# Gate and up panels with a 512-column moving operand, and the halves of their sums added outside TensorE

**Profile.** One profiled execution on the slowest core, in us unless ns is written; L12 is line 12 of the kernel. 1 busy time (PEld: TensorE's weight loads), 2 busy tenths in 40 slices (PEclk: granted clock), 3 DMA queues, 4 the chain that ended last, 5 costly groups with the idle time before them and its releaser, 6 DMA issues.

```text
span 1428.0 us, 21371 instructions
## 1 busy us (share of the span) xinstructions
PE 1369.0 (96%) x8444; PEld 1224.0 (86%) x8444; DVE 993.1 (70%) x1653; ACT 777.6 (54%) x1265; POOL 359.2 (25%) x210
## 2 busy tenths in 40 slices
PE   7999998999999997899799999999999999999997
PEld 6898888999978776899799999888888888888885
DVE  5676677888868648589865765766766666666666
ACT  5455745444655554354479998444445444445453
POOL 1530000000052104597722221122222222222222
PEclk9999999999999999999999999999999999999998
DMA  7653257889878424457555445566665666665665
GB/s 240 175 152 91 89 175 261 269 268 314 310 244 283 139 104 147 150 168 210 171 157 155 150 150 151 194 218 206 208 204 193 216 219 208 207 204 194 217 217 182
DMA packets 190323, 278.81 MB, mean 195 GB/s; under 512 B 9184, under 2 KB 120544, under 8 KB 189968
## 3 DMA queue, kind: packets, MB, share of 16 engines
q1 hardware_dynamic: 184640, 266.19, 57.5%
q10 hardware_dynamic: 5184, 10.02, 1.8%
q0 software_dynamic: 400, 1.25, 0.3%
HBM read 266.41 MB, written 11.01 MB: 194 GB/s over the span
## 4 chain that ended last, share of the span: by engine, by line
PE 79%; DVE 10%; ACT 4%; DMA 4%; issue 3%; POOL 1%; SPq 0%; DVEq 0%; ACTq 0%
PE bank L700 17%; PE bank L638 14%; PE bank L705 9%; PE bank L665 8%; PE bank L643 7%; PE bank L611 6%; PE bank L670 4%; PE bank L973 4%; PE bank L615 3%; DVE sb_lo L1388 2%; ACT sb_hi L1007 1%; PE bank L890 1%; DMA sb_raw<-w_in 1%; PE bank L909 1%; PE bank L787 1%
## 5 line engine op out<-in xcount | busy, mean ns | idle before, releaser
L1388 DVE TENSOR_TENSOR sb_lo<-sb_raw,sb_hi 128x1024 fp32r<-128x1024 f32 (+2 forms) x312 | 435.2, 1411 | 188.3 <-ACT sb_hi L1007 186.1
L1007 ACT ACTIVATE sb_hi<-sb_raw 128x1024 fp32r<-128x1024 f32 (+2 forms) x427 | 439.8, 1046 | 228.8 <-DMA sb_raw<-w_in 49.1
L1990 POOL TENSOR_TENSOR sb_lo<-sb_raw,sb_hi 128x1024 fp32r<-128x1024 f32 x116 | 284.7, 2461 | 723.7 <-ACT sb_hi L1007 723.6
L638 PE MATMUL bank<-sb_act,sb_hi 128*128 128x256 f32 x2240 | 299.6, 287 | 5.0 <-ACT sb_hi L1007 4.3
L638 PEld LDWEIGHTS bank<-sb_act,sb_hi 128*128 128x128 f32 x2240 | 281.9, 194 | 6.3 <-ACT sb_hi L1007 4.5
L700 PE MATMUL bank<-sb_hi,sb_hid_hi 128*128 128x512 f32 x600 | 234.1, 390 | 0.0
L700 PE MATMUL bank<-sb_hi,sb_hid_lo 128*128 128x512 f32 x600 | 234.1, 390 | 0.0
L705 PE MATMUL bank<-sb_lo,sb_hid_hi 128*128 128x512 f32 x600 | 161.3, 390 | 2.4 <-DVE sb_lo L1388 2.0
L643 PE MATMUL bank<-sb_act,sb_lo 128*128 128x256 f32 x1120 | 158.0, 284 | 5.1 <-POOL sb_lo L1990 4.4
L643 PEld LDWEIGHTS bank<-sb_act,sb_lo 128*128 128x128 f32 x1120 | 144.7, 192 | 6.1 <-POOL sb_lo L1990 5.3
L705 PEld LDWEIGHTS bank<-sb_lo,sb_hid_hi 128*128 128x128 f32 x600 | 112.4, 188 | 26.6 <-DVE sb_lo L1388 2.4
(11 more groups left out here) (328 smaller groups left out, 1589.0 us busy)
## 6 DMA issues: line engine op xcount, KB each, us to landing
sb_raw<-peer_uT SPq DMA_DIRECT2D x128, 512.0 KB, 3.9
sb_raw<-peer_v SPq DMA_DIRECT2D x128, 512.0 KB, 4.7
sb_raw<-w_in SPq DMA_DIRECT2D x52, 512.0 KB, 4.5
sb_ada_w<-ada_wT SPq DMA_DIRECT2D x48, 512.0 KB, 6.1
sb_raw<-w_gate SPq DMA_DIRECT2D x22, 512.0 KB, 4.4
sb_raw<-w_up SPq DMA_DIRECT2D x22, 512.0 KB, 4.6
sb_raw<-w_down SPq DMA_DIRECT2D x22, 512.0 KB, 4.4
sb_raw<-w_out SPq DMA_DIRECT2D x16, 512.0 KB, 4.4
```

Source lines behind the costliest of these rows:

```text
L638: e.matmul(bank[:, j * T:(j + 1) * T], hi[:, k, j * P:(j + 1) * P], part[:, k0 + k, :], start=i == first_i and j == 0 and k == 0 and part ...
L1007: e.activation(flat_of(i, "hi"), flat_of(i, "raw"), ACT.Copy).then_inc(hi_done[i % R], 1)
L1388: e.tensor_tensor(flat_of(i, "lo"), flat_of(i, "raw"), flat_of(i, "hi").bitcast(F32), ALU.subtract).then_inc(lo_done[i % R], 1)
L1990: e.tensor_tensor(flat_of(i, "lo"), flat_of(i, "raw"), flat_of(i, "hi").bitcast(F32), ALU.subtract).then_inc(lo_done[i % R], 1)
```

**Old kernel.**

- time, median of 3 (lowest to highest): 1430.89 us (1429.68 to 1432.53)
- time of the profiled execution: 1429.83 us
- its span in the profile: 1428.0 us
- PE busy (matmuls): 1369.0 us, 96%
- VectorE busy: 993.1 us, 70%
- ScalarE busy: 777.6 us, 54%
- GpSimd busy: 359.2 us, 25%
- chain that ended last, by engine: PE 79%, DVE 10%, ACT 4%, DMA 4%

**Task.**

```python
x = x + jnp.einsum('bsd,de->bse', merged, w_out[l])
hn = rmsnorm(x, norm_ffn_g[l])
hid = jax.nn.silu(jnp.einsum('bsd,df->bsf', hn, w_ffn_gate[l])) * jnp.einsum('bsd,df->bsf', hn, w_ffn_up[l])
x = x + jnp.einsum('bsf,fd->bsd', hid, w_ffn_down[l])
```

**Patch.**

`split_panel` takes the place of `feature_panel` for the gate and up panels. A weight tile of 128x128 was loaded twice, once for the rounded tokens and once for their remainders, each a matmul of 256 columns onto the same 256 columns of PSUM. Now one matmul moves both as 512 columns, so that the products with the rounded tokens and those with the remainders lie in two halves of a bank; a panel takes two banks instead of one. ScalarE copies the half of the remainders to SBUF, VectorE adds it to the other half. For the gate panel SiLU then follows on SBUF in place; for the up panel the sum is written to PSUM, and the product follows in two halves.

```diff
+            def split_panel(key, ready):
+
+                bank = [take(key, j) for j in range(2)]
...
+                    for j in range(2):
+                        for k in range(kb):
+                            pe.wait_ge(*ready[k0 + k])
+                            e.matmul(bank[j][:, :].rearrange("p (w t) -> p w t", w=2), hi[:, k, j * P:(j + 1) * P], act_both[:, k0 + k],
+                                     start=first and k == 0, stop=False, skip_group_check=True)
+                    pe.wait_ge(*lo_of(i))
+                    for j in range(2):
+                        for k in range(kb):
+                            ins = e.matmul(bank[j][:, 0:T], lo[:, k, j * P:(j + 1) * P], act_T.hi[:, k0 + k, :],
+                                           start=False, stop=last and k == kb - 1, skip_group_check=True)
+                        if last:
+                            ins.then_inc(*fills(key, j))
...
-                        whole(feature_panel((name, u), act_T, hn))
+                        whole(split_panel((name, u), hn))
...
-                    act.wait_ge(*full(("w_gate", u)))
-                    e.activation(hid_raw[i], by_chunk(psum(("w_gate", u))[:, :]), ACT.Silu).then_inc(*gives(("w_gate", u)))
+                    for j in range(2):
+                        act.wait_ge(*full(("w_gate", u), j))
+                        e.activation(hid_raw[i][:, j, :], psum(("w_gate", u), j)[:, T:2 * T], ACT.Copy).then_inc(*left_out.inc("w_gate", u, j))
+                    for j in range(2):
+                        act.wait_ge(*freed(("w_gate", u), j))
+                    e.activation(hid_raw[i], hid_raw[i], ACT.Silu).then_inc(*opened_gate.inc(u))
...
                     hi_until(("w_up", u))
-                    act.wait_ge(*freed(("w_up", u)))
+                    for j in range(2):
+                        act.wait_ge(*full(("w_up", u), j))
+                        if u:
+                            act.wait_ge(*up_whole.at(u - 1, j))
+                        e.activation(up_left[:, j, :], psum(("w_up", u), j)[:, T:2 * T], ACT.Copy).then_inc(*left_out.inc("w_up", u, j))
+                    for j in range(2):
+                        act.wait_ge(*freed(("w_up", u), j))
                     e.activation(hid_pair[i].hi, hid_raw[i], ACT.Copy).then_inc(*hid_hi.inc("ffn", u))
...
                     lo_until(("w_gate", u))
+                    for j in range(2):
+                        h = hid_raw[i][:, j, :]
+                        dve.wait_ge(*left_out.at("w_gate", u, j))
+                        e.tensor_tensor(h, psum(("w_gate", u), j)[:, 0:T], h, ALU.add).then_inc(*gives(("w_gate", u), j))
                     take_ada("w_gate", u)
...
                     lo_until(("w_up", u))
-                    dve.wait_ge(*full(("w_up", u)))
-                    dve.wait_ge(*freed(("w_gate", u)))
-                    e.tensor_tensor(hid_raw[i], by_chunk(psum(("w_up", u))[:, :]), hid_raw[i], ALU.mult).then_inc(*gives(("w_up", u)))
+                    for j in range(2):
+                        bank = psum(("w_up", u), j)[:, 0:T]
+                        dve.wait_ge(*left_out.at("w_up", u, j))
+                        e.tensor_tensor(bank, bank, up_left[:, j, :], ALU.add).then_inc(*up_whole.inc(u, j))
+                    for j in range(2):
+                        h = hid_raw[i][:, j, :]
+                        dve.wait_ge(*up_whole.at(u, j))
+                        dve.wait_ge(*opened_gate.at(u))
+                        e.tensor_tensor(h, psum(("w_up", u), j)[:, 0:T], h, ALU.mult).then_inc(*gives(("w_up", u), j))
                     hid_left(("ffn", u), i)
```

More of the change, by code:

```diff
@@ L92 @@
     ctx_hi=8192, ctx_lo=10240, zx=12288, zc=16384, q_T=18432, k_T=19456, kc_T=20480, attn=21504, pooled_T=22528,
-    mix_hi=0, mix_lo=2048, g1row=5120, g2row=30720, band=6144, pool_w=23552, shifted=28480,
+    mix_hi=0, mix_lo=2048, g1row=5120, g2row=30720, up_left=4096, band=6144, pool_w=23552, shifted=28480,
     s=0, cand=4096, pq_T=8192, eq=12288, s_work=14336, cand_work=14848, v12=18432, i12=18944, i12f=19456, abf=19968, keys_T=20480,
@@ L397, in build @@
         gate_open = Events(sem("gate_open"))
+        left_out = Events(sem("left_out"), [(name, u, j) for u in range(N_FFN) for name in ("w_gate", "w_up") for j in range(2)])
+        up_whole = Events(sem("up_whole"), [(u, j) for u in range(N_FFN) for j in range(2)])
+        opened_gate = Events(sem("opened_gate"), [(u,) for u in range(N_FFN)])
         unit_gelu = Events(sem("unit_gelu"), [(u,) for u in UNIT_ORDER if u >= EARLY])
@@ L456, in build @@
         first_half = {(s, t): stat_col() for s in ("ffn", "mid", "peer", "end") for t in range(NT)}
-        shifted = place("shifted", 1024)
+        shifted, up_left = place("shifted", 1024), by_chunk(place("up_left", 512))
         mid_g, ctx_junk = shifted, token_buf("ctx_junk", D)
@@ L680, in unit_panel @@
                     give(key, j)
+            def split_panel(key, ready):
+                bank = [take(key, j) for j in range(2)]
+                k0 = 0
+                for i in span[key]:
+                    hi, lo, kb = cut_of(i, "hi"), cut_of(i, "lo"), plan[i].kc
+                    first, last = i == span[key][0], i == span[key][-1]
+                    pe.wait_ge(*hi_of(i))
+                    for j in range(2):
[10 more added lines that the diff above has]
+                            ins.then_inc(*fills(key, j))
+                    k0 += kb
+                    if not last:
+                        ins.then_inc(*frees(i))
+                        yield
+                release[span[key][-1]] = [full(key, 1)]
+                for j in range(2):
+                    give(key, j)
             def whole(steps):
```

**After the run.** Run time went up by 0.54%.

The change made the kernel slower: 1437.63 us (median of 4 runs, 1435.43 to 1440.14) against 1431.29 us; the ratio is 1.0054, with a 95% interval of 1.0038 to 1.0071. The profiled execution took 1435.43 us, with a span of 1433.6 us.

The account below looks back on a forecast made before the run. TensorE was taken to set the pace; 4.8 us off it less about 2.2 us for VectorE's work at the end gave 2.6 us gained: 1428.3 us, between 1425.0 and 1433.5, chances 0.44 faster, 0.38 the same, 0.18 slower.

Parts of the forecast that it names:

- The change takes 4.8 us off TensorE at most: Gate and up panels on TensorE: 44 blocks, each 2.77 us in place of 2.88 us, save at most 4.8 us.
- Each half costs about 0.4 us, some 1.7 us a unit: VectorE's added work: four additions of 256 columns and a product in two halves, 0.4 us a half, 1.7 us a unit.
- In the first ten units VectorE just keeps up, and about 2.2 us of its added work lies on the path at the end: VectorE rises to about 152 of 162 us over ten units and keeps up; in the last units about 2.2 us is lost.
- The sum: Whole change: 4.8 us saved on TensorE less about 2.2 us for the end, so 2.6 us gained.
- Four rotating banks suffice for two-bank panels: PSUM banks of the gate and up panels: four rotating banks were held to be enough; no cost was put on them.
- The strongest way to the other side: VectorE, near full in every unit, falls behind; late remainders stall TensorE some 0.7 us a unit: 1434 us; chance of slower 0.18.

**Why the prediction was wrong.**

The prediction was 1428.3 us, 2.6 us faster; measured were 1437.63 us, 0.54% slower, outside the range.

The main cause: in the last units of the feed-forward part (8 to 10, counted from 0) VectorE, not TensorE, sets the pace. There the change's four additions a unit lengthen the path, and the time that TensorE saves is worth nothing. On VectorE unit 9 took 21.5 us in place of 19.0 us and unit 10 19.3 us in place of 17.1 us. With 7/8 of the row reductions of these units left out, so that VectorE has room, the same change (with the additions moved up in one unit) took 1426.23 us, and the kernel without the change 1427.90 us: the loss is gone, and whether 1.7 us are gained is not clear of the noise. Without that room the changed kernel took 1437.70 us. With the change left out of these three units alone the kernel took 1429.18 us, the time of before (ratio 0.9995, interval 0.9983 to 1.0007).

Step by step:

1. "The change takes 4.8 us off TensorE at most": right. A unit fell from 16.98 to 16.61 us on TensorE, 0.37 us, which would be 4.1 us over eleven units.

2. "Each half costs about 0.4 us, some 1.7 us a unit": about right. The additions took 417 and 425 ns each; as neighbours overlap, VectorE was busy 13.8 us more in the part (159.07 us before, 172.88 us after), which is 1.3 us a unit. The Trainium skill, page "VectorE: DVE Perf Modes", section on the TRN2 errata, gives (N+151)/0.96 ns for a float32 addition of N columns, by which 256 columns would take an estimated 424 ns; the traces agree.

3. "In the first ten units VectorE just keeps up, and about 2.2 us of its added work lies on the path at the end": this step failed, on two counts. The load was taken as an average up to 386 us (135.49 of 166 us busy), which hid unit 9, where the context's modulation and normalization come on top: VectorE had 16.7 us of work there and 18.3 us after the change. The remainders of the products of units 7 to 10, each the end of its unit on VectorE, followed each other in 18.4, 19.0 and 17.1 us in the kernel before, while TensorE needs 16.98 us a unit, or 18.7 us in unit 9 with its transpositions. Before, the blocks that VectorE had worked ahead absorbed that, just enough: TensorE waited 2.6 us. After, they followed in 18.0, 21.5 and 19.3 us, together 58.8 us in place of 54.5 us, and these 4.3 us are the 4.2 us by which the first matmul of the next panel came later, counted from the first gate matmul (191.9 to 196.1 us). The sum had 1.7 us for the last unit and some 0.5 us for the one before; they lost 2.3 and 2.4 us. VectorE was not busy without a break in the three units (47.1 us before, 51.6 us after). Part of its waiting was for weight blocks, some of whose transfers were queued behind VectorE's own row reductions.

4. The other count in that step: the 4.8 us saved on TensorE were added in full. A lead that TensorE has won by unit 8 (2.7 us) is lost if VectorE arrives no earlier. It didn't: its remainder of unit 7 started 127.7 us after the first gate matmul before and 127.6 us after. The change puts copies and additions between a panel and its remainder: in unit 1 the remainder came 27.8 us after the first gate matmul in place of 25.3 us, and what the following units gained only made up for that by unit 7. The sum should have been taken for the engine that ends last in each stage, not as savings of one less additions on another.

5. "Four rotating banks suffice for two-bank panels": wrong. In the one unit where the context's transpositions take two of the four, the up panel waited 4.8 us for the gate panel's banks. The granted clock in the 3.26 us after that wait was 0.55, so mostly the lower level of 1.2 GHz, and eight matmuls of 512 columns took those 3.26 us in place of 1.84 us. The Trainium skill, page "TensorE: Matmul & The Clock Gate", section "What's actually happening", says that the clock is held low by default and released by activity, and the trace agrees. But taking this wait away gave nothing back, since VectorE's pace lay right behind it: with the additions moved up in that unit the wait was gone, the unit still took 21.0 us on VectorE and the time stayed at 1437.70 us, and with the change left out of that unit it stayed at 1437.62 us. By itself it is enough for a loss: with the change in that unit and in no other the kernel took 1436.21 us, against 1430.63 us before on the same chip.

6. The strongest way to the other side was named as VectorE falling behind and stalling TensorE by 0.7 us in every unit, at 1434 us. The engine was right, the place was not: TensorE did not stall in any unit up to 8. It waited 1.2 and 4.8 us in unit 9 and 2.8 us in the last down panel, and the price was higher.

7. What was missed too: with two banks a panel the first gate panel waits for the second bank of the norm as well. The first gate matmul came 2.67 us after the norm's first transposition before, 3.45 us after, so 0.8 us of the 5.0 us that the part grew by; in all other traces too it was 2.7 to 2.9 us with the old panel first and 3.45 us or more with the new one. That it is the bank is argued from the order in which banks are taken; no run tested it.

How much the bank wait alone would still cost if VectorE had room was not tried: the run with room also had the additions moved up. Nor was it separated how much of the lengthening on VectorE goes through the transfers that its row reductions hold up.

**What to carry to other kernels.**

Before work is moved from a busy engine to one with room, look at the room in each stage, unit by unit, and at where the receiving engine finishes each unit: the average over ten units hid the one that had no room left. A saving on one engine counts only in the stages that this engine ends, and a lead won ahead of a stage that another engine paces is given back. When a panel takes two banks in place of one, count the banks at the place where something else takes some of them too, and see what must happen before they are given back. But take such a wait away in an experiment before it is called the cause, since another limit can lie right behind it.

**What the runs showed of the hardware.**

One matmul of 512 columns in place of two of 256 saved little because twice the columns take almost twice the time: 16 matmuls of 256 columns took 1.92 us, so 120 ns from start to start, 8 of 512 columns took 1.84 us, so 230 ns, and the 32 pairs of a unit that were merged saved 0.37 us, so 12 ns a pair. The Trainium skill, page "TensorE: Matmul & The Clock Gate", section "Wait — 56ns, not 53.3ns?", gives 2.5 ns as a matmul's fixed cost at full clock; the 12 ns of these matmuls on rounded float32 are more, and the measurement decides.

A subtraction on VectorE that starts while GpSimd works on one is much slower. The last remainder of the part took 3.41 us in place of 1.22 us, while GpSimd did the same kind of work; the timelines of DVE and POOL in the kernel before:

```profile
405.19 3.41 DVE L1388 TENSOR_TENSOR sb_lo<-sb_raw,sb_hi 128x1024 fp32r<-128x1024 f32 x1
```

```profile
404.24 8.98 POOL L1990 TENSOR_TENSOR sb_lo<-sb_raw,sb_hi 128x1024 fp32r<-128x1024 f32 x3 [47.74 <-ACT sb_hi L1007]
```

The Trainium skill, page "GPSIMD Engine Reference", section "Specifications", says that the two engines share their way to SBUF and get into each other's way when VectorE reads two inputs there; the trace agrees. The order of the starts counts: a row reduction that also reads two inputs in SBUF and started at 404.04 us, 0.2 us ahead of GpSimd, took its usual 1.22 us, while one that started at 550.68 us, 0.3 us after GpSimd, took 3.29 us; and in the two kernels with short row reductions the last remainder started 0.9 and 2.5 us ahead of GpSimd and took 1.22 us. TensorE's wait of 2.0 us before (2.8 us after) is for the slowed instruction. So giving remainders to the idle GpSimd would not simply make room on VectorE; this was not tried.
